# Closing the seven-product down projections straight into the tokens, in another order of products

### Which function is being tuned?

```python
def ffn_half_step(h, shift, scale, gate, g, w_in, w_out):
    a, b = jnp.split(modulate(rms_norm(h, g), shift, scale) @ w_in, 2, axis=-1)
    return h + FFN_RESIDUAL_WEIGHT * gate * ((jax.nn.silu(a) * b) @ w_out)

def sq_relu_mlp(h, w1, w2):
    return jnp.square(jax.nn.relu(h @ w1)) @ w2
...
x = x + g2 * sq_relu_mlp(h, w_mlp1[l], w_mlp2[l])
```

### Which lines change?

1. **Order of products and banks.** Ordinary half steps run P1, P2, P3, P5, P6, P4, P7 (`DOWN`). In the closing steps they run P1, P6, P7, P5, P4, P3, P2 (`CLOSING`), and the regions are placed so that a bank is complete after P6 (with P1), P7 (alone), P4 (with P5) and P2 (with P3). Each of these four raises `down_made`.
2. **Last two steps of the second half interleaved.** For each part TensorE does every product of the last but one step and then the same product of the last (`last_steps`). The first half keeps its order of half steps.
3. **Gated products straight into the tokens.** `fold7` and `update` of the down phase are replaced by `close(j)`: ScalarE copies P1 once P6 is made; VectorE does three additions (u2 = P6 + copy, u3 = P7 + u2, t = P5 + u2) and eight gated updates of `h`, four of which read PSUM directly. `h_ready` is raised by the last update of each quarter of `h`, chunk 2j + 1 before chunk 2j.
4. **Who waits for what.** TensorE enters a part of the second half when `close` of the same part has written the tokens (`h_ready`), not when a fold is done. VectorE's order in the middle is: close 0, preparation 11, close 1, preparation 12, preparation 13. The norm behind a down phase squares and sums the chunks in the order 1, 0, 3, 2, 5, 4, 7, 6 (`chunk_order`).
5. **Waits.** The wait for the weight slot and for `seven_prep` now stands before every product, since `product` makes one.

The core of the diff:

```diff
 PRODUCTS = ("P1", "P2", "P3", "P7", "P5", "P6", "P4")
+CLOSING = ("P1", "P6", "P7", "P5", "P4", "P3", "P2")
+DOWN = ("P1", "P2", "P3", "P5", "P6", "P4", "P7")
+DOWN_PLACE = {"P1": (0, 0), "P6": (0, 1), "P5": (1, 0), "P4": (1, 1), "P2": (2, 0), "P3": (2, 1)}
+BANK_ENDS = ("P6", "P7", "P4", "P2")
...
-                last = last_down(ph)
-                eng.wait_ge(h_ready, last.at.h + (c + 1) * (last.tokens // LAT))
+                if last.kind == "down7":
+                    eng.wait_ge(h_ready, last.at.h + 4 * (c // 2) + (2 if c % 2 else 4))
...
-                def half_step(g, i, np_):
+                def product(g, i, np_, name):
 
                     t = g * steps + i
                     s = unit_in(ph.at.unit, t)
                     pe.wait_ge(seven_prep, ph.at.prep + t + 1)
...
+                    if i == 0 and name == "P1":
+                        if g:
+                            pe.wait_ge(h_ready, ph.at.h + 4 * (np_ + 1))
+                        else:
+                            pe.wait_ge(seven_folded, ph.at.fold + np_ - 1)
...
+                def half_step(g, i, np_):
+
+                    last, before = i + 1 == steps, np_ and i + 2 == steps
+                    for name in CLOSING if last or before else DOWN:
+                        m = product(g, i, np_, name)
+                        if last and name in BANK_ENDS:
+                            m.then_inc(down_made, 1)
+                        elif name == "P1" and np_ == last:
                             m.then_inc(weights_used, 1)
+                        elif np_ and not last and name == ("P2" if before else "P7"):
+                            m.then_inc(seven_step, 1)
+
+                def last_steps(np_):
+
+                    for name in CLOSING:
+                        m = product(1, steps - 2, np_, name)
+                        if np_ == 0 and name == "P1" or np_ and name == "P2":
+                            m.then_inc(weights_used, 1)
+                        if np_ and name == "P3":
+                            m.then_inc(seven_step, 1)
+                        m = product(1, steps - 1, np_, name)
+                        if name in BANK_ENDS:
+                            m.then_inc(down_made, 1)
...
-                    copy7(ph, j)
+                    act.wait_ge(down_made, down_at(ph, j, "P6"))
+                    act.activation(sums_of(ph, j)[0], down_region(j % 2, "P1"), ACT.Copy).then_inc(down_copied, 1)
...
+                    dve.wait_ge(down_copied, ph.at.dfold + j + 1)
+                    n = mark(tt(u2, p("P6"), copy, ALU.add))
+                    n11 = mark(add(copy, 0, 0))
+                    made("P7")
+                    marked(n)
+                    link(tt(u3, p("P7"), u2, ALU.add))
+                    n22 = mark(add(u3, 1, 1))
+                    n21 = mark(add(u3, 1, 0))
+                    made("P4")
+                    n = mark(tt(t, p("P5"), u2, ALU.add))
+                    marked(n22)
+                    add(p("P5"), 1, 1).then_inc(h_ready, 1)
+                    marked(n21)
+                    add(p("P4"), 1, 0).then_inc(h_ready, 1)
+                    marked(n)
+                    n12 = mark(add(t, 0, 1))
+                    made("P2")
+                    marked(n12)
+                    add(p("P3"), 0, 1).then_inc(h_ready, 1)
+                    marked(n11)
+                    add(p("P2"), 0, 0).then_inc(h_ready, 1)
...
-                fold7(ph, 0)
+                close(0)
                 down7_prep(ph, steps)
-                fold7(ph, 1)
+                close(1)
                 down7_prep(ph, steps + 1)
-                update(0)
-                update(1)
...
-                for j in range(2, 4):
-                    fold7(ph, j)
-                    update(j)
+                close(2)
+                close(3)
```

More of the change, by code:

```diff
@@ L580, in made_at, with down_at, down_region, chunk_order @@
             return 3 * (ph.at.fold + j) + event + 1
-        def region(b, product, last_bank=6):
+        def down_at(ph, j, product):
+            return 4 * (ph.at.dfold + j) + BANK_ENDS.index(product) + 1
+        def down_region(b, product):
+            if product == "P7":
+                return PS[:, 6 + b, 0:HALF]
+            bank, half = 3 * b + DOWN_PLACE[product][0], DOWN_PLACE[product][1]
+            return PS[:, bank, half * HALF:(half + 1) * HALF]
+        def chunk_order(ph):
+            if ph.shifted or ph.what == "final":
+                if ph.at.h and last_down(ph).kind == "down7":
+                    return (1, 0, 3, 2, 5, 4, 7, 6)
+            return tuple(range(ph.chunks))
+        def region(b, product):
             if product == "P4":
-                bank, half = (6, b) if last_bank == 6 else (6 + b, 0)
+                bank, half = 6, b
             else:
@@ L1001, in mix2_row @@
+                for i in range(steps - 2):
+                    half_step(0, i, 0)
+                    half_step(0, i, 1)
+                for np_ in range(2):
+                    half_step(0, steps - 2, np_)
+                    half_step(0, steps - 1, np_)
+                for i in range(steps - 2):
+                    half_step(1, i, 0)
+                    half_step(1, i, 1)
+                last_steps(0)
+                last_steps(1)
             def mix2_row(ph, k, m_):
@@ L1695, in stats @@
                 link(act.activation(root_table[:, :], eps[0:1, :], ACT.Sqrt))
-                for c in range(ph.chunks):
+                for c in chunk_order(ph):
                     if s.src is h:
@@ L2277, in fold7 @@
                 dve.wait_ge(seven_made, made_at(ph, j, 1))
-                if ph.kind == "up7" and ph.which != "mlp":
+                if ph.which != "mlp":
                     tt(c11, p("P2"), c21, ALU.add)
@@ L2364, in down7, with close, made, add @@
                 set_gate(ph)
-                def update(j):
-                    dve.wait_ge(seven_folded, ph.at.fold + j + 1)
-                    for e, (n, (a, b, cnd)) in enumerate((2 * j + k, half) for k in range(2) for half in HALVES):
-                        g = 2 * n + cnd
-                        stt(h[:, n, a:b], sums_of(ph, j)[e], gate[:, g:g + 1], h[:, n, a:b], ALU.mult, ALU.add)\
-                            .then_inc(h_ready, 1)
+                def close(j):
+                    p = lambda name: down_region(j % 2, name)
+                    copy, t, u2, u3 = sums_of(ph, j)
+                    def made(name):
+                        dve.wait_ge(down_made, down_at(ph, j, name))
+                    def add(part, k, half):
+                        n, (a, b, cnd) = 2 * j + k, HALVES[half]
+                        g = 2 * n + cnd
+                        return stt(h[:, n, a:b], part, gate[:, g:g + 1], h[:, n, a:b], ALU.mult, ALU.add)
+                    dve.wait_ge(down_copied, ph.at.dfold + j + 1)
[19 more added lines that the diff above has]
+                    add(p("P2"), 0, 0).then_inc(h_ready, 1)
                 feeds = 2 if ph.ada else 0
```

49 lines of the change are left out of this document (24 added, 25 removed).

### What did one profiled run look like?

How to read it: one execution, slowest core, us unless ns; L and a number is a source line. 1 busy time by engine, 2 the same in 40 slices (tenths; PEclk the granted TensorE clock), 3 DMA queues, 4 the chain that set the end, 5 groups by cost and what they waited for, 6 DMA issues and landing times.

```text
span 3286.1 us, 41038 instructions
## 1 busy us (share of the span) xinstructions
PE 3207.4 (98%) x15462; PEld 2463.8 (75%) x15462; DVE 1911.6 (58%) x3783; ACT 631.9 (19%) x1327; POOL 161.0 (5%) x307
## 2 busy tenths in 40 slices
PE   7999999999999999999999999999999999999999
PEld 5888865548888878888667888544488887756888
DVE  5887842638887787778353624555285684654100
ACT  2000023421000020000342002355210000254100
POOL 0000000000000000000000100000000000000000
PEclk9999999999999999999999999999999999999999
DMA  7554522114554345544324853311142332331543
GB/s 275 164 173 148 173 71 67 43 52 160 173 164 155 124 147 167 161 158 137 101 75 136 290 166 126 119 52 58 38 168 90 122 122 77 132 101 39 167 153 102
DMA packets 115189, 422.76 MB, mean 129 GB/s; under 512 B 13040, under 2 KB 16368, under 8 KB 112976
## 3 DMA queue, kind: packets, MB, share of 16 engines
q1 hardware_dynamic: 75232, 265.32, 25.0%
q0 software_dynamic: 39504, 154.77, 14.7%
q10 hardware_dynamic: 288, 0.36, 0.0%
HBM read 418.29 MB, written 1.31 MB: 128 GB/s over the span
## 4 chain that ended last, share of the span: by engine, by line
PE 93%; DVE 3%; ACT 2%; issue 1%; DMA 1%; DVEq 0%; ACTq 0%; SPq 0%
PE PS L930 30%; PE PS L982 18%; PE PS L875 11%; PE PS L1457 6%; PE PS L1038 6%; PE PS L1432 3%; PE PS L1360 2%; PE PS L1003 2%; PE PS L1278 2%; PE PS L1109 1%; PE PS L1523 1%; PE PS L1216 1%; PE PS L779 1%; PE PS L770 1%; PE PS L1070 1%
## 5 line engine op out<-in xcount | busy, mean ns | idle before, releaser
L875 PE MATMUL PS<-xn,ring 128*128 128x256 f32 (+1 forms) x1504 | 372.0, 408 | 2.8 <-ACT xn L1726 2.3
L875 PEld LDWEIGHTS PS<-xn,ring 128*128 128x128 f32 x1504 | 283.9, 190 | 89.0 <-issue 45.9
L930 PE MATMUL PS<-xn,ring 128*128 128x256 f32 x1312 | 301.4, 383 | 3.7 <-ACT xn L1717 3.7
L930 PEld LDWEIGHTS PS<-xn,ring 128*128 128x128 f32 x1312 | 246.8, 191 | 56.5 <-issue 19.1
L1457 PE MATMUL PS<-xn,arena 128*128 128x512 f32 (+1 forms) x640 | 256.3, 533 | 0.0
L982 PE MATMUL PS<-xn,ring 128*128 128x256 f32 x752 | 223.7, 379 | 0.0
L2237 DVE SCALAR_TENSOR_TENSOR mix<-arena,cond,mix 128x1024 f32<-128x1024 f32 x182 | 222.6, 1278 | 0.0
L982 PE MATMUL PS<-arena,ring 128*128 128x256 f32 x784 | 202.1, 380 | 0.2
L982 PE MATMUL PS<-xn 128*128 128x256 f32 x752 | 193.0, 379 | 0.0
L1038 PE MATMUL PS<-arena,ring 128*128 (+1 forms) x864 | 186.8, 379 | 0.0
L2406 DVE SCALAR_TENSOR_TENSOR h<-PS,gate,h 128x256 f32<-128x256 f32 x64 | 26.8, 478 | 266.8 <-PE PS L1038 179.7
(11 more groups left out here) (355 smaller groups left out, 4953.5 us busy)
## 6 DMA issues: line engine op xcount, KB each, us to landing
ring<-stream SPq DMA_DIRECT2D x500, 512.0 KB, 3.7
arena<-fed_w POOLq DMA_DIRECT2D x200, 512.0 KB, 4.0
arena<-pair_m POOLq DMA_DIRECT2D x8, 1536.0 KB, 7.1
mix<-fed_w POOLq DMA_DIRECT2D x24, 512.0 KB, 3.9
arena<-pair_n POOLq DMA_DIRECT2D x8, 1024.0 KB, 5.2
mix<-gate_sums POOLq DMA_DIRECT2D x32, 256.0 KB, 4.4
mix<-na_bias POOLq DMA_DIRECT2D x8, 512.0 KB, 4.0
h<-xT SPq DMA_DIRECT2D x1, 1024.0 KB, 6.5
```

The source lines that it names most:

```text
L875: m = pe.matmul(PS[:, bank, 0:tokens], ring[:, s, k * P:(k + 1) * P], xn[:, k, 0:tokens], start=k == 0, stop=k == DC - 1)
L930: m = pe.matmul(out, weights, moving, start=k == 0, stop=k == 3)
```

### How fast was the old version?

| what | us |
|---|---|
| median of 3 runs | 3289.75 |
| lowest and highest run | 3288.23, 3290.12 |
| span of the profiled execution | 3286.1 |
| TensorE busy (matmul) | 3207.4, 98% |
| VectorE busy | 1911.6, 58% |
| ScalarE busy | 631.9, 19% |
| granted TensorE clock, mean share of full | 0.997 |

### What happened to the run time?

The edit hardly moved the run time (+0.35%).

| | us |
|---|---|
| before, median of 7 runs | 3290.12 (3288.23 to 3292.92) |
| changed, median of 7 runs | 3301.88 (3299.99 to 3303.24) |
| changed to before | 1.0035, 95% interval 1.0025 to 1.0044 |
| span of the profiled execution of the changed kernel | 3300.5 (before 3286.1) |

A forecast was written before the change was run, and what follows sets the result against it. TensorE, 93% of the chain that ended last, was taken to bound the kernel. 4 x 1.7 + 4 x 2.6 - 3 x 2.5 - 2.85 = +6.9 us on a median of 3289.75 gave 3296.6 us, range 3293.2 to 3302.0.

The forecast's parts named there:

- Middle: Between a down phase's halves: TensorE's right part waits for close 1's token updates, starting at 387.4 instead of 385.66; 1.7 us lost.
- Interleave: Last two steps of a down phase: TensorE waits after one product for step 21's preparation; 2.6 us lost per phase.
- End: End of each down phase: the last square starts earlier after the last matmul; 2.5 us gained three times, 2.85 in the fourth.
- Waits: Before every product in the down phases: 1176 products newly get two waits each; taken as 0, at most 3.5 us.
- Sum: Whole kernel: middle and interleave costs less the gains at the ends, 6.8 + 10.4 - 10.35 = +6.9 us.
- without a new fall: Likeliest case, whole kernel: the summed costs and gains with no new clock fall, 3296.6 us within 1.5 us; chance 0.42.
- the clock falls in the new pause: Rival, behind the interleave's pause: half clock costs 1.7 us a fall, 3298.3 to 3303.4; chance 0.38, shared with costly waits.
- 2323.73: Profile row before the change: after 2.82 us idle the granted clock stayed at 1.00; taken as evidence against a fall.
- 2785.95: Profile row at the fourth phase's end: after 1.57 us idle the granted clock was 0.53; taken as agreeing with a fall.
- The range: Whole kernel's time: from 3293.2 us (the smaller loss) to 3302.0 us (three falls of the clock).
- may vanish: End of the fourth down phase: the existing clock fall may go as the gap gets shorter, 0.8 us less.
- the pause isn't there: Rival, last two steps: the interleave is free, -3.5 us, 3286.2; chance 0.06, shared with no middle wait.

The follow-up runs named there:

- e3: The changed kernel with the first half's two parts folded again by seven additions, token updates behind step 12's preparation; 3295.61 us, 1.0019 of the kernel before.
- e2: The changed kernel with the last step of each down phase prepared in the tiles of step 0; 3285.39 us, 0.9986 of the kernel before.
- e5: The changed kernel with the two waits only before the first product of each step and part; 3300.62 us, 1.0035 of the kernel before.
- e4: The changed kernel with six extra identity products, read by nobody, between the interleave's first and second product; 3297.05 us, 1.0024 of the kernel before.
- again: The changed kernel without any edit, timed a second time; 3301.48 us, 1.0037 of the kernel before.
- e1: The changed kernel with the last two steps of the second half run step by step again; 3294.96 us, 1.0013 of the kernel before.

### Why was the prediction right, and what it missed?

- **Middle, 1.7 us a phase**: right. The waits at the two starts grew by 0.20 and 1.49, in the third phase by 0.15 more (why is open); e3 takes 1.70 away.
- **Interleave, 2.6 us a phase**: right. 137.79 - 133.50 - 1.70 = 2.59 in the second phase, and the cause (step 21 reuses step 19's tiles) is shown by e2, which changed the tiles and nothing else about the order.
- **End, a gain of 2.5, three times, and 2.85**: right. The last square moved by 3.99 - 1.53 = 2.46 and 3.99 - 1.11 = 2.88, with ScalarE last in three phases and VectorE in the fourth, as foretold. VectorE was done at E + 1.08 where the rows gave 1.1. In the changed kernel an update of the tokens takes 477 ns from PSUM, and 475 and 482 ns from two tiles in SBUF. The surcharge for a PSUM source that the Trainium skill (VectorE: DVE Perf Modes, "The TRN2 errata") would have added did not come.
- **Waits, 0**: right, by the phase lengths of e5.
- **Sum, +6.9**: the phases of e4, the changed kernel with TensorE kept busy in the pauses, are 4.29, 4.28, 4.43 and 4.29 longer than before, 17.3 together, less the 10.4 at the ends. Its median is 6.9 over that of the kernel before, but the interval reaches from 4.9 to 10.9 us, so that the tenth agrees is luck.
- **The clock**: here the forecast failed, as to its likeliest case. That was the one "without a new fall", with 3296.6 us; measured were 3301.9. In the four profiles that have the bare pause (changed, again, e3, e5) the clock was down behind 10 of 16 pauses, at 1.4 to 1.7 us each, and the medians of changed and filled kernel differ by 4.8. The case was among the rivals ("the clock falls in the new pause"), its price of 1.7 was right, and the range held the time because of it. The step that failed is the choice of the row: the idle stretch of 2.82 before 2323.73 was taken as a sign against, as the nearest in length, and 2785.95 with 1.57 as a sign for; one example of each tells no more than that both occur. Of the shorter new pause, 1.25 us idle in the middle, no fall came in 24 cases (six profiles). The Trainium skill (TensorE: Matmul & The Clock Gate, "HAM oscillation") warns of pauses between bursts of matmuls, but of longer ones than any of these. So the row of 2323.73 doesn't speak against the page, as the prediction has it, and the 10 falls go beyond its warning.
- **The range** was held by 0.1 us: it ends at 3302.0, and the median is 3301.88. Three falls at 1.7 on top of 3296.6 make 3301.7, so the range's end had 0.3 to spare by its own working. The measured time lies 5.3 over the forecast, where the falls are worth 3.1 us in the changed kernel's profile (two) and 5.1 in its repetition's (three). That the time lies inside is in part luck. The direction, slower by over 0.2%, had 0.61 and came.
- **The fall behind the fourth phase**, in the kernel before at 2786.4, "may vanish", the prediction says, 0.8 us less, and leaves it out of the sum. It did vanish: in none of the nine profiles with the new close is the clock down there, in the changed kernel it is 1.00 from 2799 to 2806. From the fourth phase's last record to the end of the span there are 504.26 us before and 500.73 in the changed kernel's repetition, 3.5 less, of which the end gain explains 2.9. Since there is one profile of the kernel before, it isn't shown that the shorter gap is the reason.
- **The rival "the pause isn't there"** was put at 3286.2, 1.1 us too high (e2): the short wait that the change made long was itself a loss in the kernel before, and goes as well.

The spans of the two profiled executions are 14.3 us apart. Of these, +20.4 lie in the down phases, -8.2 between and behind them, and +2.1 ahead of the first, which no edit touches: it starts between 314.1 and 320.6 us in the ten profiles. Open is why the start differs, and where the clock falls outside the down phases (in the changed kernel near 1607 us, in e4 none there).

### What carries over to other kernels?

When an order of work is compressed so that two steps finish together, the second one's inputs are wanted a whole step earlier: look first at what frees their buffers, since a preparation that is just in time today becomes a pause. What a result is closed with depends on what waits for it. In the middle TensorE only wanted its banks back, and a short fold let it go on 1.7 us sooner in each phase than writing the result straight to its last place; at the end the norm wants the tokens themselves, and there writing them straight, with the new order of products, gained 0.30 us in three phases and 0.88 in the fourth (e1), the interleave the rest. A fold at the end together with the interleave was not run. And a pause of TensorE in dense work should be priced with a fall of the clock behind it, not as the pause alone: here it came in more than half of the cases, and filling the pauses gave back 4.8 us (3.6 against e5), where the pauses themselves, with what they bought at the phases' ends, took 2.1 (e4 against e1).

### What did the runs show of the hardware that was not expected?

- An idle stretch of 2.6 us between dense matmuls was followed or accompanied by a lowered clock in 10 of 16 cases, in the changed kernel's profile twice with 0.50 and 0.51 granted over 3.4 us, and never where identity products filled it (0 of 4). An idle stretch of 1.25 us in the same work never was (0 of 24). Which of the four long pauses is hit differs between executions of the same program.
- Filling the pause with work that nobody reads, with no other change, made the kernel faster, by 4.8 us between the medians (3.6 against e5).
- Instructions of VectorE that read PSUM and update SBUF kept the duration of those that read SBUF (477 ns against 475 and 482), and ScalarE's table load ahead of a copy did not delay the copy (E - 4.06 with and without).
